# Summing the two gated branches of a mixer block on VectorE instead of GpSimd

**Trace summary.** One profiled execution on the slowest core, in us unless ns is written; L12 is line 12 of the kernel. 1 busy time (PEld: TensorE's weight loads), 2 busy tenths in 40 slices (PEclk: granted clock), 3 DMA queues, 4 the chain that ended last, 5 costly groups with the idle time before them and its releaser, 6 DMA issues.

```text
span 3606.0 us, 61774 instructions; the slowest of 8 cores (3566.7 to 3606.0 us)
## 1 busy us (share of the span) xinstructions
PE 3241.2 (90%) x21709; PEld 2091.1 (58%) x21709; DVE 2246.4 (62%) x3473; ACT 1355.7 (38%) x2326; POOL 776.9 (22%) x937
## 2 busy tenths in 40 slices
PE   4988998985999898989887799999999998999995
PEld 1455665653665565656555466666666665666663
DVE  4455555653551655266167797888888875777766
ACT  2225555552223322332244344555555541221111
POOL 0001202131223532462342110111111100121213
PEclk8889999997999999999999999999999998999997
DMA  8235453215777998798765585554555324477684
GB/s 187 65 61 76 73 72 81 46 32 111 125 121 158 185 175 173 137 203 149 159 134 125 119 134 109 99 101 91 103 107 103 69 90 165 172 224 227 209 240 119
DMA packets 147599, 462.58 MB, mean 128 GB/s; under 512 B 16216, under 2 KB 57432, under 8 KB 137944
## 3 DMA queue, kind: packets, MB, share of 16 engines
q0 software_dynamic: 67328, 229.06, 39.4%
q1 hardware_dynamic: 73056, 160.36, 14.4%
q10 hardware_dynamic: 6912, 69.21, 5.8%
HBM read 574.95 MB, written 105.43 MB: 189 GB/s over the span
## 4 chain that ended last, share of the span: by engine, by line
PE 70%; DVE 11%; DMA 9%; issue 5%; ACT 2%; POOL 2%; SPq 0%; DVEq 0%; ACTq 0%; POOLq 0%
PE ps L671 43%; PE ps L470 6%; PE ps L751 6%; PE ps L703 5%; PE ps L477 3%; DMA src<-w_g 2%; PE ps L614 2%; PE ps L541 2%; DMA cq<-c8S 1%; DMA slabP<-w_out 1%; DVE sums L1433 1%; DMA pS<-pst 1%; DVE cg L1514 1%; DMA xt<-x 1%; DVE da L1468 1%
## 5 line engine op out<-in xcount | busy, mean ns | idle before, releaser
L949 ACT ACTIVATE cp<-ps 128x344 f32<-128x344 f32 x684 | 309.9, 456 | 1035.1 <-PE ps L671 495.1
L470 PE MATMUL ps<-hT,slabA 128*128 128x344 bf16 x2304 | 411.3, 321 | 12.6 <-ACT pst L851 8.4
L671 PE MATMUL ps<-us,src 128*128 128x344 bf16 x2112 | 352.6, 310 | 45.1 <-ACT cp L949 44.7
L671 PE MATMUL ps<-ur,sums 128*128 128x344 bf16 x2112 | 353.8, 311 | 19.0 <-DVE up L1496 19.0
L1337 DVE TENSOR_TENSOR T<-ps,cq 128x512 f32<-128x512 f32 (+4 forms) x360 | 217.1, 605 | 226.7 <-PE ps L541 152.7
L671 PE MATMUL ps<-ur,src 128*128 128x344 bf16 x2112 | 353.5, 310 | 0.0
L913 ACT ACTIVATE PT<-T,negc 128x512 bf16<-128x512 f32 (+4 forms) x360 | 235.0, 654 | 273.1 <-DVE T L1337 122.4
L1496 DVE TENSOR_TENSOR up<-ps,cp 128x344 f32<-128x344 f32 x396 | 202.2, 513 | 176.5 <-ACT cp L949 145.7
L470 PEld LDWEIGHTS ps<-hT,slabA 128*128 128x128 bf16 x2304 | 228.9, 101 | 143.6 <-issue 29.3
L671 PEld LDWEIGHTS ps<-us,src 128*128 128x128 bf16 x2112 | 204.0, 98 | 157.0 <-issue 58.9
L671 PEld LDWEIGHTS ps<-ur,sums 128*128 128x128 bf16 x2112 | 207.3, 98 | 122.6 <-issue 20.0
(11 more groups left out here) (157 smaller groups left out, 5564.0 us busy)
## 6 DMA issues: line engine op xcount, KB each, us to landing
dsrc<-wdS ACTq DMA_DIRECT2D x48, 1408.0 KB, 7.6
src<-w_up POOLq DMA_DIRECT2D x55, 768.0 KB, 8.5
src<-w_g POOLq DMA_DIRECT2D x48, 768.0 KB, 9.9
slabP<-w_ap POOLq DMA_DIRECT2D x48, 512.0 KB, 7.5
slabP<-w_out POOLq DMA_DIRECT2D x48, 512.0 KB, 5.2
actS<-st SPq DMA_DIRECT2D x66, 344.0 KB, 3.7
wdS<-w_down POOLq DMA_DIRECT2D x16, 1408.0 KB, 13.1
xt<-x SPq DMA_DIRECT2D x24, 688.0 KB, 7.6
```

The source lines that it names most:

```text
L470: ins = e.matmul(bank(n % 2)[:, 0:TN], lhsT=slabA[slot_of(slab)][:, k, :], rhs=hT[:, k, t * TN:(t + 1) * TN], start=(k == 0), stop=(k == 15))
L671: ins = e.matmul(bank(bk)[:, 0:TN], lhsT=wt[:, k * 128:(k + 1) * 128], rhs=rhs, start=(k == 0 and which in (1, 5, 2)), stop=(k == n - 1), ...
L949: e.activation(out=cp[m - 1][:], in_=bank(i % 2)[:, 0:TN], func=AF.Copy).then_inc(act_done, T.mark(act_done, (f"copy {m}", i)))
```

**Timings so far.**

| what | value |
|---|---|
| time, median of 3 runs | 3601.45 us (3598.91 to 3605.34) |
| profiled execution: its own time, its span | 3607.5 us, 3606.0 us |
| spans of the eight cores | 3566.7 to 3606.0 us |
| PE busy | 3241.2 us (90%) |
| VectorE (DVE) busy | 2246.4 us (62%) |
| ScalarE (ACT) busy | 1355.7 us (38%) |
| GpSimd (POOL) busy | 776.9 us (22%) |
| the three groups with their output projections (from 900 to 1830 us) | PE 864.5, DVE 428.7, POOL 349.0 us busy |
| chain that ended last | PE 70%, DVE 11%, DMA 9%, issue 5% |

**Computes.**

```python
def mixer_block(h, w_in, b_in, w_attn_o, pool_w, pool_scale, w_pool_o, w_out):
    z = h @ w_in + b_in
    q, k, v, f_logit, u, g_attn, g_pool = jnp.split(z, SPLIT_IDX, axis=-1)
    ...
    attn = forgetting_attention(q, k, v, logf)
    pool = multiscale_pool(u, pool_w, pool_scale)
    m = jax.nn.sigmoid(g_attn) * (attn @ w_attn_o) + jax.nn.sigmoid(g_pool) * (pool @ w_pool_o)
    return m @ w_out
```

**Modification.** The addition of the two gated halves is issued by VectorE as the last instruction of `gated(u)`, directly behind the second branch's second multiplication, and GpSimd's program no longer has it. Operands, shape and buffers are the same. The readers of the event wait on VectorE's semaphore. In GpSimd's program the loads of `slabP` no longer have the sums ahead of them.

```diff
--- before.py
+++ after.py
@@ -747,7 +747,7 @@
                     for t in range(2):
                         n, bk = small_bank()
                         for k in range(16):
-                            p.wait_ge(pool_done, ("m", g, k))
+                            p.wait_ge(dve_done, ("m", g, k))
                             ins = e.matmul(bank(bk)[:, 0:TN],
                                            lhsT=slabP[(g * 32 + 16 + oc) % 3][:, k * 128:(k + 1) * 128],
                                            rhs=mT[:, k, t * TN:(t + 1) * TN], start=(k == 0), stop=(k == 15))
@@ -1176,7 +1176,7 @@
 
         if i >= 2:
             g, c = UNITS[i - 2][1:3]
-            p.wait_ge(pool_done, ("m", g, c))
+            p.wait_ge(dve_done, ("m", g, c))
         else:
             for n in (0, 1):
                 p.wait_ge(put_ast[n], 38 + n)
@@ -1442,7 +1442,7 @@
                 if before is not None:
                     p.wait_ge(dve_done, ("u piece", g, before))
                 if g == 1:
-                    p.wait_ge(pool_done, ("m", 2, 15))
+                    p.wait_ge(dve_done, ("m", 2, 15))
                     if v == 6:
                         p.wait_ge(pe_done, ("mix", 2, 15, 1))
                 e.tensor_tensor(out=dst, in0=a, in1=b, op=ALU.subtract).then_inc(
@@ -1541,6 +1541,15 @@
             e.tensor_tensor(out=dst, in0=cg[i % 2][:], in1=cv[i % 2][:], op=ALU.mult).then_inc(
                 dve_done, T.mark(dve_done, ("act", i)))
 
+        def merged(u):
+
+            g, c = divmod(u, 16)
+            p.wait_ge(dve_done, ("gated", u, 1, 1))
+            if g:
+                p.wait_ge(pe_done, ("mix", g - 1, 15, 1))
+            e.tensor_tensor(out=mT[:, c, :], in0=gb[u % 2][0][:], in1=gb[u % 2][1][:], op=ALU.add).then_inc(
+                dve_done, T.mark(dve_done, ("m", g, c)))
+
         def gated(u):
 
             for w in range(2):
@@ -1554,6 +1563,7 @@
                     dst = gb[u % 2][w][:, t * TN:(t + 1) * TN]
                     e.tensor_tensor(out=dst, in0=bank(5 + SMALL["branch", u, w, t] % 3)[:, 0:TN], in1=dst,
                                     op=ALU.mult).then_inc(dve_done, T.mark(dve_done, ("gated", u, w, t)))
+            merged(u)
 
         def post_piece(i):
 
@@ -1791,15 +1801,6 @@
         for n in range(3):
             load_slabP(n)
 
-        def merged(u):
-
-            g, c = divmod(u, 16)
-            p.wait_ge(dve_done, ("gated", u, 1, 1))
-            if g:
-                p.wait_ge(pe_done, ("mix", g - 1, 15, 1))
-            e.tensor_tensor(out=mT[:, c, :], in0=gb[u % 2][0][:], in1=gb[u % 2][1][:], op=ALU.add).then_inc(
-                pool_done, T.mark(pool_done, ("m", g, c)))
-
         def kept(i):
 
             p.wait_ge(dve_done, ("c22", i))
@@ -1896,7 +1897,6 @@
                 if k == "U" and late >= 0 and late % 5 == 0 and late // 5 < 16:
                     cast_down(late // 5)
                 if k == "G" and a >= 2:
-                    merged(i - 2)
                     load_slabP(g * 32 + a + 1)
                 squares_beside_(i)
                 post_piece(i)
@@ -1904,8 +1904,6 @@
                 i = step[1]
                 k, g, a, b = UNITS[i]
                 if k == "G":
-                    merged(i - 1)
-                    merged(i)
                     load_slabP(g * 32 + 17)
                     load_slabP(g * 32 + 18)
                 else:
```

**Estimate beforehand.** The prediction took PE to set the pace in the three mixer groups, with the order of GpSimd's program as the cost. Its terms gave 3601 - 20 - 4 - 1 + 3 = 3579, forecast as 3580 us, range 3570 to 3592.

**After the run.** About level: a run takes 0.48% less time than it did.

The change made the kernel faster: 0.9952 of the time before, 95% interval 0.9930 to 0.9974. Against the 3601.45 us before that is 17 us (9 to 25). The ratio puts the kernel at 3584 us; the forecast was 3580 us, with a range of 3570 to 3592. Runs in which one die ran at a lower clock are left out of every comparison.

What follows compares the result with a forecast made beforehand.

Steps and rivals of the forecast that it cites:

- The late second slab is the cost: Output projection's start: slab 17's load stands behind GpSimd's last two sums; PE stands 8.5 us, three groups lose 30.3 us.
- 10 us of the 30.3 are left, so 20 are saved: Output projections: slab 17 in time, slab 18 still 1.5 us late, more in later groups; 20 us saved.
- 4 us of slow clock come back: PE's matmuls behind the stop: 2 us of slow clock per group, of which 4 us return in all.
- The shorter hand-over gives 1 us: PE's wait for a group's last sum, 0.36 us in the profile, shortens; 1 us gained.
- VectorE's 42 us of additions come back as shorter bf16 sums: VectorE: 48 additions of about 0.87 us, 42 us; up to 0.9 us per unit returns without GpSimd's sum alongside.
- PE has few waits for VectorE here: Mixer groups: PE seldom waits for VectorE, so its added work costs little, 3 us.
- 3 us charged for units with post work: Units with post work: VectorE's added work costs 3 us.
- The four terms: Whole kernel: 20 us from earlier loads, 4 us clock, 1 us hand-over, less 3 us charged for VectorE.
- the first and third terms: Output projections: 20 us from earlier weight loads and 1 us from the shorter hand-over.
- the charge for VectorE: Units with post work: 3 us added to the time for VectorE's additional work.
- The rival forecast: VectorE gets no relief, additions delay bank releases: 42 us on PE's path against 25 gained, about 3618 us; chance 0.03 slower.

**Why the prediction was right.**

**The main cause.** Nearly all of the 17 us come from earlier loads, not from a faster sum. GpSimd's program had its last two sums of a group ahead of two weight loads that needed neither of them. At each start of an output projection PE stood still for 8.5 to 12.0 us (on the slowest core) behind a load issued about 10 us later than it could have been (that of slab 17, the weights of the second output tile). With the sum left on GpSimd and only those loads moved ahead, the mixer stretch (gate units and output projections of all three groups) fell by 15.0 us, of the 17.8 us that the change brought. With the sum on VectorE and the loads held where they were, the time was 1.0013 of before (0.9985 to 1.0041). What PE waited for from 880 to 1880 us (us in total, times, longest), before and then after:

```profile
PE ps L751 <- DMA slabP<-w_out: 30.3, 3, 12.0
PE ps L671 <- ACT cp L949: 29.0, 17, 4.3
PE ps L703 <- DVE gb L1555: 14.7, 7, 4.8
```

```profile
PE ps L671 <- ACT cp L949: 54.5, 30, 3.9
PE ps L751 <- DMA slabP<-w_out: 16.1, 4, 8.5
PE ps L671 <- DVE gb L1496: 3.0, 3, 1.0
...
PE ps L703 <- DVE gb L1564: 0.3, 1, 0.3
```

The wait for `slabP` fell by 14.2 us on the cores shown, the slowest of each execution. The other two names changed places, and that is not a loss of 25 us. The window after also holds some 35 us more of the FFN, where PE waits for `cp` too. Counted as gaps over 0.4 us between matmuls, mean of the cores, the gates of the second and third group had 35.4 us before and 35.7 after. The name goes with the engine that does the sum: with the sum on GpSimd and the loads early, PE still had 15.7 us for L1555; with the sum on VectorE and the loads held, it had 0.2 us for that multiplication (L1564 there). Why it changes is open.

Point by point:

- *The late second slab is the cost; PE stands 8.5 us for it in the first group, 30.3 us in the three.* Right, as above.
- *10 us of the 30.3 are left, so 20 are saved.* This term was too big, and it is the step that missed. Gaps in the three output projections fell from 30.7 to 15.4 us, mean of the cores, so 15.3 were saved. The estimate took one more set of weights (slab 18, for the third output tile) and one landing time, 11.3 us. It went wrong in three places (all means of the cores). In the third group the load of slab 18 took 16.1 us, beside the loads of the FFN's operands, and PE stood 7.7 us for it, against 2.4 and 1.8 us in the first two groups. The slabs behind it were late too (11.2 and 10.6 us for slabs 19 and 20 in the first group), because PE, being earlier, asks for them while the crowd of loads is still there: 3.5 us of gaps in the first two groups. And PE wanted slab 18 already 8.6 us after its issue, where the estimate had 9.8. With all loads for the next group held back until the output projection's end, the load of slab 18 took 5.2 to 5.3 us and no gap was left (that kernel as a whole took 3641.5 us). The Trainium skill, in "DMA: Bandwidth & Descriptors", section "Issuing engines are not separate DMA queues", states that loads issued by GpSimd and by SyncE end up on the same DMA engines and interleave. The traces agree: 10.2 to 16.1 us for this load beside SyncE's loads, 5.2 to 5.3 without them.
- *4 us of slow clock come back.* Right in kind, 3.1 us in size. At the full clock the matmuls start 0.146 us apart; the time above that, of starts 0.2 to 0.4 us apart, fell in the output projections from 6.2 to 3.1 us. Behind the 8.51 us stop before, 17 matmuls took 4.61 us where 17 ahead of it took 2.64; behind the 2.84 us stop after, 49 took 7.31 us. The granted clock shows the same (stretch, its length, PE busy, clock, DMA share, GB/s), before and then after:

```profile
1101.00:1106.00 5.00, 4.32 (x17) 0.53 1.03 195
```

```profile
1084.00:1092.00 8.00, 7.12 (x49) 1.00 1.00 186
```

  0.53 of full speed is the lower level, 1.2 of 2.4 GHz, for nearly all of those 5 us. With the shorter stop the clock stayed at the upper level.
- *The shorter hand-over gives 1 us.* Right: PE's waits for the last sum, 1.1 us in all, are gone. With the sum left on GpSimd and only the loads moved, they were 2.2 us on the slowest core, so here the faster engine does have a small part.
- *VectorE's 42 us of additions come back as shorter bf16 sums.* Right, nearly in full. VectorE's lines from 860 to 1880 us (count, busy us, mean ns), before and then after:

```profile
L1433 DVE TENSOR_TENSOR sums<-src 128x1024 bf16<-128x1024 bf16 x104 | 111.8, 1075 | 25.2 <-DMA src<-w_g 24.7
...
L1568 DVE SCALAR_TENSOR_TENSOR mix<-mix,cvec,rstd 128x688 f32<-128x688 f32 x42 | 50.7, 1259 | 0.0
```

```profile
L1433 DVE TENSOR_TENSOR sums<-src 128x1024 bf16<-128x1024 bf16 x107 | 75.6, 706 | 41.0 <-DMA src<-w_g 40.6
...
L1550 DVE TENSOR_TENSOR mT<-gb,gb 128x688 bf16<-128x688 f32 x48 | 45.6, 951 | 5.0
L1578 DVE SCALAR_TENSOR_TENSOR mix<-mix,cvec,rstd 128x688 f32<-128x688 f32 x48 | 42.1, 928 | 0.0
```

  The additions cost 45.6 us, and the bf16 sums lost 36.2. The scaling of `mix`, which the estimate did not name, took 8.6 us less too, though six more of them lie in the window. From 880 to 1060 us none of the bf16 sums shown (L1433) took over 691 ns any more, where the longest had been 1594 and still was 1595 with the sum left on GpSimd. The Trainium skill, "SBUF — State Buffer", section "Who interferes with whom", states that a VectorE instruction with two inputs in SBUF contends with a GpSimd instruction that reads SBUF. The traces agree: a bf16 sum was longer by 0.9 us beside a GpSimd sum, and was not with that sum gone.
- *PE has few waits for VectorE here; 3 us charged for units with post work.* The first half overlooked something: the trace before has 14.7 us of them, in the second and third group (L703 above). They did not grow, and the charge was not found there: the gates of the second and third group are 0.9 and 0.4 us shorter. The cost lies at the group's end: the sum of the group's last unit but one stands ahead of an addition (c22, which empties a PSUM bank) that PE needs next, and PE waits 1.0 us for it, once per group. With the two exchanged the waits vanished and the first group's gates went from 208.9 to 207.2 us (207.1 before the change).

The four terms read 20, 4, 1 and -3, a gain of 22 us; measured by stage they are 15.3 of gaps (the hand-over among them) and 3.1 of clock in the output projections, less 0.5 in the gates: 17.9. So the first and third terms together were 5.7 us too big and the clock's 0.9. That the forecast still came within 4 us is partly luck, as the charge for VectorE was 2.5 us too big the other way. The rival forecast, all 42 us of additions on PE's path, did not occur: the kernel that had the additions without the early loads was 4.1 us slower in the mixer stretch.

**What to carry to other kernels.**

An engine's program is also the queue in which its loads are issued: whatever computes ahead of a load and waits for something later holds back the load too. Before moving work to another engine, look at what stands behind it in program order; here four calls in another order, with no engine changed, gave 15 of the 18 us. And when a stop is removed, count the loads again at the earlier times at which they will be wanted, against all that shares the DMA engines then: the loads behind the first one kept half of the gaps alive (15.4 of 30.7 us).

**What the runs showed of the hardware.**

- A 512 KB casting load of weights issued by GpSimd took 5.2 to 5.9 us with no load for the next group under way, 10 to 11 us beside the six loads of a group's inputs (`bp`, `attnG`, `poolG`, 5.5 MB in all), and 14 to 16 us beside the two loads of the FFN's operands (2752 KB each). The last two are slabs 18 to 20 of the kernel after; all are means of the cores.
- Moving 48 additions of 128x688 (876 ns median on VectorE, 1652 on GpSimd) onto the busier engine left that engine's busy time where it was (2246.4 and 2242.8 us over the whole kernel), as its bf16 sums and its scalings of `mix` took 45 us less between 860 and 1880 us. With the loads early and the sum left on GpSimd these two kinds took 1095 and 1230 ns in the mean; with the loads held and the sum moved, 683 and 928 ns.
- After a stop of 8.5 us PE came back at a granted clock of 0.53, and 17 matmuls took 2 us longer than at full speed; after a stop of 2.8 us it was 1.00 from the first matmul.
